# Front end of a streaming encoder layer: loads on SyncE's queue, x transposed tile by tile, row sums of squares on ScalarE

## What was changed

It touches the front end and renames or joins some semaphores elsewhere.

- SP issues every load. Its order is: x (four, a semaphore for each tile), the 13 transfers of rows, weight block 0, the wait for `xt`, `xt_keep`, blocks 1 and 2, `cache_conv`, `c_re`, `c_im`, `b_re`, `b_im`, block 3, the four router transfers, then the v blocks as before. ACT issues no load.
- PE transposes x tile by tile as each lands: 12 groups of four transposes, 128x384 in a bank. DVE copies groups 0 to 2 of a tile, ACT group 3.
- ACT squares the untransposed tile with a running sum (96x2048 to 96x1). 1/rms is made on 96x3. DVE multiplies the identity by it to a diagonal (three times 96x96), and PE spreads it over 128 partitions with three products with ones, in PSUM bank 5, from where DVE's `xn` instructions read it.
- DVE writes all four parts of `x_low`, in two pairs: xn groups 0 and 1, x_low 0 and 1, xn groups 2 and 3, x_low 2 and 3. POOL writes none.
- ACT: sqrt and the copy of `cv` now stand ahead of the high half of block 0, exp behind x_high. The transposes of `cache_conv` and ACT's copy of them move from before block 0 to behind block 3.
- `dt_rows` on DVE stands behind its copies and waits for all rows.

```diff
-            for b, s in enumerate(U_PLAN[:2]):
-                load(s, slots.use(s), cols(w_in, b * 256, 256), 256)
-            sp.wait_ge(sem("xt_act"), 4)
-            sp.wait_ge(sem("xt_dve"), 4)
-            sp.dma_start(xt_dram, at(XT, KD * N)).then_inc(sem("xt_out"), 16)
-            for b in (2, 3):
+            ...
+            load(U_PLAN[0], slots.use(U_PLAN[0]), cols(w_in, 0, 256), 256)
+            sp.wait_ge(sem("xt_act"), NT)
+            sp.wait_ge(sem("xt_dve"), 3 * NT)
+            sp.dma_start(xt_dram, at(XT, KD * N)).then_inc(sem("xt_keep"), 16)
+            for b in (1, 2):
                 load(U_PLAN[b], slots.use(U_PLAN[b]), cols(w_in, b * 256, 256), 256)
+            sp.dma_start(at(CACHE, DC, rows=PAD), i_["cache_conv"][0, 0]).then_inc(sem("bc_in"), 16)
+            for h, name in enumerate(("c_re", "c_im")):
+                ...
+            for h, name in enumerate(("b_re", "b_im")):
+                ...
+            load(U_PLAN[3], slots.use(U_PLAN[3]), cols(w_in, 3 * 256, 256), 256)
...
             low(w_high_uv, U_PLAN[0], 0)
-            po.wait_ge(sem("xt_out"), 16)
-            for g in range(2):
-                po.wait_ge(sem("x_high"), g + 1)
-                part = slice(g * 4 * N, (g + 1) * 4 * N)
-                po.tensor_tensor(x_low[:, part], at(XN, KD * N)[:, part], x_high[:, part], ALU.subtract).then_inc(sem("x_low0"), 1)
...
-            pe.wait_ge(sem("x_in"), 64)
+            for n in range(NT * 4):
+                j, g = divmod(n, 4)
+                if g == 0:
+                    pe.wait_ge(sem(f"tile_in{j}"), 32 if j == NT - 1 else 16)
+                ...
+                for c in range(4):
+                    last = pe.transpose(pb[:, g, c * TOK:(c + 1) * TOK], nat[:, j, 4 * g + c, :], ident[0:TOK, 0:TOK])
...
+            pe.wait_ge(sem("r_diag"), NT)
+            for j in range(NT):
+                last = mm(pb[:, 5, j * TOK:(j + 1) * TOK], ones[0:TOK, :], at(RDIAG, NT, TOK, rows=TOK)[:, j, :], True, True)
+            last.then_inc(sem("r_all"), 1)
...
+                act.activation(at(UT, D, rows=TOK), at(XNAT, NT, D, rows=TOK)[:, j, :], ACT.Square,
+                               accum_out=at(RROW, NT, rows=TOK)[:, j:j + 1]).then_inc(sem("sq1"), 1)
...
             for g in range(4):
+                for k in range(4 * g, 4 * g + 4):
+                    v.scalar_tensor_tensor(xn[:, k, :], xt[:, k, :], cv[:, c_mix + k:c_mix + k + 1], pb[:, 5, 0:N], ALU.mult, ALU.mult)\
+                        .then_inc(sem("xn_ready"), 1)
+                if g % 2 == 1:
+                    dve.wait_ge(sem("xt_keep"), 16)
+                    for gg in (g - 1, g):
+                        dve.wait_ge(sem("x_high"), gg + 1)
+                        part = slice(gg * 4 * N, (gg + 1) * 4 * N)
+                        v.tensor_tensor(x_low[:, part], at(XN, KD * N)[:, part], x_high[:, part], ALU.subtract).then_inc(sem("x_low"), 1)
```

More of the change, by code:

```diff
@@ new lines, in _ @@
+            sp.dma_start(at(LD, 2, rows=PAIRS), i_["log_dt"][0].rearrange("(r c) -> r c", c=2)).then_inc(sem("rows_in"), 16)
+            row(0, 0, "norm_mix_g")
+            row(0, 16, "norm_ffn_g")
+            row(0, 32, "conv_b")
+            row(0, 40, "conv_ln_g")
+            row(0, 48, "conv_ln_b")
+            row(0, 56, "d_skip")
+            row(0, 64, "lam_re")
+            row(0, 96, "lam_im")
+            row(1, 32, "state_ssm_re")
+            row(1, 64, "state_ssm_im")
+            cw = i_["conv_w"][0].rearrange("k (c p) -> (k c) p", p=P)
@@ new lines, in _ @@
+            for t in range(2):
+                sp.dma_start(at(ROWS + (2 + t) * P, P, rows=124), cw[124 * t:124 * t + 124, :]).then_inc(sem("rows_in"), 16)
+            load(U_PLAN[0], slots.use(U_PLAN[0]), cols(w_in, 0, 256), 256)
[3 more added lines that the diff above has]
+            for b in (1, 2):
+                load(U_PLAN[b], slots.use(U_PLAN[b]), cols(w_in, b * 256, 256), 256)
@@ L540, in _ @@
             last.then_inc(sem("cache_t"), 1)
[L542 to L551, removed]
             slots.loop(V_PLAN, 4)
@@ L850, in _ @@
[L850 to L858, removed]
@@ L866, in _ @@
-            for m in range(0, KD // 2, 2):
-                act.wait_ge(sem("xt_t"), m + 1)
-                act.activation(xt[:, 2 * m:2 * m + 2, :], pb[:, 0:2, 0:N], ACT.Copy).then_inc(sem("xt_act"), 1)
-            def squares(src, dst, n_ready, out):
-                for g in range(4):
-                    n_ready(g)
-                    act.activation(dst[:, 4 * g:4 * g + 4, :], src[:, 4 * g:4 * g + 4, :], ACT.Square).then_inc(out, 1)
-            def xt_ready(g):
-                act.wait_ge(sem("xt_act"), g + 1)
-                act.wait_ge(sem("xt_dve"), g + 1)
@@ L879, in _ @@
-            squares(xt, xn, xt_ready, sem("sq1"))
+            for j in range(NT):
+                act.wait_ge(sem("xt_t"), 4 * j + 4)
+                act.activation(xt[:, 12:16, j * TOK:(j + 1) * TOK], pb[:, 3, 0:4 * TOK].rearrange("p (k n) -> p k n", n=TOK), ACT.Copy)\
+                    .then_inc(sem("xt_act"), 1)
+                if j > 0:
+                    act.wait_ge(sem("sq1"), j)
+                act.activation(at(UT, D, rows=TOK), at(XNAT, NT, D, rows=TOK)[:, j, :], ACT.Square,
+                               accum_out=at(RROW, NT, rows=TOK)[:, j:j + 1]).then_inc(sem("sq1"), 1)
@@ L1180, in _ @@
-            dve.wait_ge(sem("sums_all"), 1)
-            r = root(pb[:, 5, 0:N], N, [at(SBT + n * N, N) for n in range(3)], 1.0 / D, sem("var"), (sem("root"), 1))
-            dve.wait_ge(sem("cv_out"), 1)
-            for k in range(KD):
-                v.scalar_tensor_tensor(xn[:, k, :], xt[:, k, :], cv[:, c_mix + k:c_mix + k + 1], r, ALU.mult, ALU.mult)\
-                    .then_inc(sem("xn_ready"), 1)
-            dve.wait_ge(sem("xt_out"), 16)
-            for g in range(2, 4):
-                dve.wait_ge(sem("x_high"), g + 1)
-                part = slice(g * 4 * N, (g + 1) * 4 * N)
-                v.tensor_tensor(x_low[:, part], at(XN, KD * N)[:, part], x_high[:, part], ALU.subtract).then_inc(sem("x_low1"), 1)
+            ss, vv, sd, t_ = (at(RROW + NT * n, NT, rows=TOK) for n in range(4))
@@ new lines, in _ @@
+            dve.wait_ge(sem("sq1"), NT)
+            v.tensor_scalar(vv, ss, 1.0 / D, EPS, ALU.mult, ALU.add).then_inc(sem("var"), 1)
+            dve.wait_ge(sem("var"), 1)
+            dve.wait_ge(sem("root"), 1)
+            chain(v.reciprocal(sd, sd))
+            chain(v.tensor_tensor(t_, sd, sd, ALU.mult))
+            chain(v.tensor_tensor(t_, t_, vv, ALU.mult))
+            chain(v.tensor_scalar(t_, t_, -0.5, 1.5, ALU.mult, ALU.add))
+            chain(v.tensor_tensor(sd, sd, t_, ALU.mult))
```

188 lines of the change are left out of this document (94 added, 94 removed).

## The program it belongs to

```python
def rmsnorm(x, g):
    r = lax.rsqrt(jnp.mean(xf * xf, axis=-1, keepdims=True) + EPS)
    return xf * r * g

xn = rmsnorm(x, norm_mix_g)
proj = xn @ w_in                 # (288, 2048) @ (2048, 7168): u | v_a | v_b | g_a | g_b
y_s, new_re, new_im = s5_scan(u, state, lam, log_dt, b, c, d_skip)
v = v_a * sigmoid(v_b)           # then a causal depthwise convolution, width 31
...                              # GLU, conv projection, w_out, residual, 32 experts, final norm
```

## Where the time went without the edit

| | us |
|---|---|
| median of 3 runs | 1591.19 |
| lowest, highest | 1588.74, 1599.97 |
| the profiled execution's own time | 1584.9 |
| its span | 1583.2 |
| PE busy in it | 1359.2 (86%) |
| DVE busy | 771.7 (49%) |
| POOL busy | 516.1 (33%) |
| ACT busy | 344.2 (22%) |

### Profiler output for the unedited kernel

How to read it: one execution, slowest core, us unless ns; L and a number is a source line. 1 busy time by engine, 2 the same in 40 slices (tenths; PEclk the granted TensorE clock), 3 DMA queues, 4 the chain that set the end, 5 groups by cost and what they waited for, 6 DMA issues and landing times.

```text
span 1583.2 us, 22965 instructions
## 1 busy us (share of the span) xinstructions
PE 1359.2 (86%) x9152; PEld 1148.1 (73%) x9152; DVE 771.7 (49%) x921; ACT 344.2 (22%) x478; POOL 516.1 (33%) x216
## 2 busy tenths in 40 slices
PE   0399998998889886798989986999999999999940
PEld 0299996665566564788989975978787887878840
DVE  0899205999999999347480345111111111111126
ACT  0433431111101111433223333111111111111113
POOL 0566753333213331667586724000000000000013
PEclk9999998997898788799999997999999999999975
DMA  9315552232322141145164550199999999999974
GB/s 209 113 57 159 172 172 77 85 96 92 106 72 87 53 159 53 58 157 205 61 215 136 172 216 18 52 406 417 399 414 409 409 412 409 420 421 411 387 226 116
DMA packets 119323, 328.87 MB, mean 208 GB/s; under 512 B 17670, under 2 KB 91966, under 8 KB 104344
## 3 DMA queue, kind: packets, MB, share of 16 engines
q1 hardware_dynamic: 102672, 319.30, 53.8%
q10 hardware_dynamic: 15943, 4.38, 1.4%
q0 software_dynamic: 672, 4.72, 1.2%
HBM read 316.28 MB, written 12.11 MB: 207 GB/s over the span
## 4 chain that ended last, share of the span: by engine, by line
PE 50%; DVE 17%; issue 14%; DMA 12%; ACTq 2%; POOL 2%; ACT 2%; DVEq 1%; SPq 0%; POOLq 0%
PE pb L464 48%; DMA weights<-in_w_exp_up 6%; DMA arena<-in_w_exp_up 5%; DVE arena L1359 3%; DVE arena L1306 3%; DVE arena L1305 3%; DVE arena L1320 1%; ACTq L854 1%; DMA arena<-slot_rows,arena 1%; POOL x_low L343 1%; PE pb L820 1%; DVEq L1357 1%; DVE arena L1622 1%; DVE arena L1630 0%; DMA slot_rows<-weights 0%
## 5 line engine op out<-in xcount | busy, mean ns | idle before, releaser
L464 PE MATMUL pb<-arena 128*64 128x256 f32 (+7 forms) x2528 | 351.7, 361 | 65.0 <-DVE arena L1328 35.3
L464 PE MATMUL pb<-arena,weights 128*128 128x288 f32 (+1 forms) x2048 | 389.1, 353 | 7.3 <-ACT arena L965 7.3
L464 PEld LDWEIGHTS pb<-arena,weights 128*128 128x128 f32 x2048 | 320.5, 197 | 81.4 <-issue 22.8
L464 PEld LDWEIGHTS pb<-arena 128*128 128x128 f32 (+5 forms) x2528 | 255.2, 172 | 154.3 <-DVE arena L1328 38.0
L330 POOL TENSOR_TENSOR w_low<-weights,w_high 128x2048 fp32r<-128x2048 f32 x40 | 194.2, 4872 | 118.3 <-ACT w_high L887 118.3
L416 POOL COPY arena<-arena 128x1024 f32 x31 | 32.4, 1046 | 480.7 <-PE pb L464 480.7
L1359 DVE SCALAR_TENSOR_TENSOR arena<-arena 128x318 f32<-128x318 f32 x232 | 164.3, 779 | 0.0
L330 POOL TENSOR_TENSOR w_low<-weights,w_high_uv 128x2048 fp32r<-128x2048 f32 x24 | 111.3, 4652 | 94.3 <-ACT w_high_uv L887 94.3
L464 PE MATMUL pb<-weights,arena 128*64 128x256 f32 x1024 | 116.0, 382 | 5.0 <-DMA weights<-in_w_exp_up 3.0
L1553 DVE TENSOR_SCALAR arena<-pb 128x512 f32 x32 | 22.2, 692 | 192.8 <-PE pb L464 192.8
L887 ACT ACTIVATE w_high<-weights 128x2048 fp32r<-128x2048 f32 x40 | 76.3, 1914 | 160.2 <-PE pb L464 66.5
(11 more groups left out here) (265 smaller groups left out, 1767.0 us busy)
## 6 DMA issues: line engine op xcount, KB each, us to landing
weights<-in_w_in SPq DMA_DIRECT2D x28, 2048.0 KB, 8.1
weights<-in_w_exp_gate SPq DMA_DIRECT2D x16, 2048.0 KB, 13.5
weights<-in_w_exp_up SPq DMA_DIRECT2D x16, 2048.0 KB, 17.8
weights<-in_w_exp_down SPq DMA_DIRECT2D x16, 2048.0 KB, 9.5
arena<-in_w_exp_gate SPq DMA_DIRECT2D x16, 2048.0 KB, 13.8
arena<-in_w_exp_up SPq DMA_DIRECT2D x16, 2048.0 KB, 18.3
arena<-in_w_exp_down SPq DMA_DIRECT2D x16, 2048.0 KB, 9.7
weights<-in_w_ssm_glu SPq DMA_DIRECT2D x8, 2048.0 KB, 7.7
```

The source lines that it names most:

```text
L464: return pe.matmul(out, lhsT, rhs, start=first, stop=last)
```

## A guess before measuring

PE bounds the v blocks, with DVE's preparation only 3.0 us from being the bound. Block 1's -42.5 shrinks to -27.4 at block 7: 1584.9 - 27.4 = 1557.5, with the 6.3 distance a median of 1564, range 1547 to 1578.

## On the chip

New time over old: 0.9756, so faster.

| | before | changed |
|---|---|---|
| median (us) | 1594.23 of 4 runs | 1555.55 of 4 runs |
| lowest, highest | 1588.74, 1599.97 | 1553.73, 1556.84 |
| profiled execution, its span | 1584.9, 1583.2 | 1555.8, 1553.8 |

The ratio is 0.9756, interval 0.9716 to 0.9796: faster, inside the predicted range, 8.5 us under the predicted 1564 (the forecast started from the first three runs of before, median 1591.19; the fourth took 1597.27). The two profiled spans differ by 29.4 us, where the sum said 27.4.

What follows compares the result with a forecast made beforehand.

Steps and rivals of the forecast that it cites:

- step 1: x and rows at the start: x landed at 13.3, sqrt done at 20.2, r there at 22, eight xn end at 25.5.
- 2 and 3: Block 0 landing at 21.4, POOL busy 23.3 to 32.7, PE's second pass at 35.5 instead of 78.3, -42.8 us.
- step 4: Start of DVE's preparation: at 41.8, 33.9 us earlier; its end moves by 36.3 because a 2.4 us lock is gone.
- 5: Block 1 begins at 48.8 instead of 91.3, -42.5 us; cache transposes behind block 3 hidden in PE's 1.07 us wait.
- step 8: The rest: c and b land at 46 to 50, needed by DVE at about 62; nothing charged; squares and sums hidden.
- bounds for block 0: Limits on block 0's landing: not before 18, and 25 at the slower 213 GB/s.
- Step 6: Block 7: PE alone 126.6, preparation ends 128.8, 3.3 us late, 9.2 more of POOL's lock, v products at 139.1.
- The rival without a stall: At block 7, preparation ends before POOL takes up the block, so neither lock nor restart: -42.5 us, 1549; chance 0.20.
- Step 7: PE's restart after standing 12.5 us before block 7: +2.1 and 0.4 us; block 7 in effect at 141.6, -27.4 us.
- The sum to the median: Whole kernel: profiled 1584.9 - 27.4 = 1557.5, plus the same 6.3 us distance to the median, giving 1564.
- Step 3: Weights and x_low: DVE's x_low meets POOL's second half until 32.7, two end at 35.4, PE's second pass at 35.5.

Runs made afterwards that it cites:

- e3: Changed kernel with DVE's first pair of v products moved into the preparation, ahead of the B and C part: median 1548.2 us, ratio 0.972 to the kernel before.
- e6: Changed kernel with POOL writing no low halves for blocks 1 to 11, ACT writing a plain copy there (results differ): median 1555.0 us, 2 runs.
- e2: Kernel before with only the loads moved to SP in the new order, cache transposes behind block 3: median 1566.4 us, ratio 0.984.
- e9: Six more runs of the changed kernel with x_low 0 and 1 written by POOL again: median 1560.9 us, ratio 0.982 to the kernel before.
- e11: Kernel before with three more DVE clearings of 128x2048 (5.4 us in all) inside the preparation: median 1598.7 us, ratio 1.004.
- e8: Changed kernel with x_low 0 and 1 written by POOL again, behind its two halves of block 0: 1548.9 us, 1 run.

## Review

### Why the prediction was right

By its steps, predicted and measured: 1, x 13.3 (13.5), sqrt done 20.2 (20.3). 2 and 3, block 0 landed 21.4 (21.9), POOL starts at 23.3 (23.94), second pass 35.5 (35.35). 4, preparation 41.8 (41.48). 5, block 1 at 48.8 (48.26), and the cache transposes did cost nothing (block 4 -42.5). 8, B and C at 46 to 50 (47.3). None of these is off by more than 0.7. One of step 1 is: r was to be there at 22, but PE's products for it only began at 22.11 and took 1.59 us, so `xn` began at 23.84, 1.8 late. It cost nothing, because DVE had to wait for POOL at `x_low` anyway, as step 8 had reckoned. One number of step 8 was off by 12 us on the harmless side: DVE needed B and C at 74, not at 62, since POOL's four halves in a row (18.32 us from 48.29) fell ahead of that place and not behind it. The bounds for block 0 (18 and 25) were wider than needed, and the 328 GB/s of the earlier trace rows was the right price for it to within 0.5 us.

**Step 6**, the one that decided: the preparation's own end 128.8 (129.2), block 7's two halves 9.2 (7.9), v products done at 139.1 (138.1). e3 shows that PE alone is at 126.6, e6 that lock is what makes 39.7 us of work last 95.6, e2, e9 and e11 that being late by a little costs 10 to 12 us. The rival without a stall was rightly kept apart by its own condition. e3 takes the wait away by another way, and its scan is 42.7 earlier than before's, where the rival said 42.5. e8, one part away from the changed kernel, meets the condition itself (preparation ended at 127.2, POOL at 130.12). That the preparation's end came within 0.4 us of the forecast was partly luck: I moved the end of the old one as it stood, lock included. Twelve halves of POOL lie ahead of block 7's as before, but they fall on other steps of DVE, and e8 and e9 differ by 12 us at the end with 1 us of phase. Beside that the shortfall of 3.3 us is small.

**Step 7**: the restart was mis-sized, 2.5 predicted, 1.4 measured (e3's scan is 13.1 earlier than the changed kernel's, its block 7 only 11.7). With the 1.0 in step 6 that is the 2.0 us between -27.4 and -29.4, to the rounding.

**The sum to the median** was the larger miss: some 6.5 of the 8.5 us. I carried the 6.3 us between the profiled execution and the median of before over to the changed kernel, as if it were noise of the chip. Nothing made it carry over: the profiled execution of before was among its fastest (eight of the 84 runs took less), and the changed kernel's first profiled execution (1555.8) stands at its median (1555.6). That is chance in which execution the profile caught. Part of the distance may be the kernel's own, runs of before that lost the race at block 7: the changed kernel loses it in both profiled executions, and its ten runs lie within 9.4 us. Then before's median has some of the cost in it that the changed kernel pays in those, and the difference of the medians, 31 to 39 us, is larger than the 29.4 of the traces. This is argued, not shown.

**The part that was misjudged without moving the sum** is `x_low` on DVE. Step 3 has the 4.7 us that DVE stands behind POOL's second half, and step 4 charges the preparation with it. What I didn't draw from it is that the part can cost on balance when the preparation is what decides: e8 without it won 8.3 us at the scan, e9 lost 3.6. Its value can't be given as one number as long as block 7 waits in one execution and not in another. Where neither kernel waits there (e3 at 221.4, e8 at 226.2) `x_low` on DVE is worth 4.8 us, the 4.85 of PE's second pass. No run has the v product in front and `x_low` on POOL.

### What to carry to other kernels

When a change brings one engine forward by more than another, work out who is then late at the next meeting point, and whether a lock or a queue turns being late by 1 us into 10: here 42.5 us of gain at block 4 became 30.8 at block 7. The way out was not to make the late engine faster but to move the one small instruction that the other waits for ahead of the long tail (13.1 us at the scan for moving two v products). And a spread of run times in two groups may be a race in the program: push it over the edge on purpose, and take the edge away, and see whether the groups follow. Take a profile of a run of the slow group too, which is missing here.

### What the runs showed of the hardware

- VectorE's instructions with two SBUF operands, and `tensor_scalar` on 128x512 f32, each wait for a whole instruction of POOL: four of 0.5 us take 10.3 beside two halves (e2, e8, e9, e11). When POOL has several in a row, one VectorE instruction gets through where one of POOL's ends and the next begins, seen from 128x32 to 128x512: the changed kernel's POOL runs four halves from 48.29 in 18.32 us, and the preparation moves by four products of 0.19 us in that time. Not every instruction waits: `xn` with an operand in PSUM took 0.436 us each beside POOL. "SBUF — State Buffer" of the Trainium skill, section "Who interferes with whom", says that `tensor_scalar` can contend as well, when it enters a two-port mode; the 10.3 against 2.0 us agree.
- The lock's price depends on phase, and so do whole kernels: two executions of one program, 1.03 us apart at block 4, ended the preparation 12 us apart (e8, e9).
- `b_im` landed 23.3 us after its issue on a queue of its own beside two weight loads, and 6.8 us after it in line behind them, with 3.20 us of issue instead of 18.39. I had held both possible. The company seems to be dear, and not the queue: `c_im`, of the same size, took 4.3 us on ACT's queue in the kernel before, issued at 30.80 when both weight loads had landed (29.8).
- A PE idle for 11.58 us took 3.79 us for its next pass instead of 2.28. Its granted clock was 0.50 (1.2 GHz) from 136 to 140 and 1.00 (2.4 GHz) from 142 on; without the wait (e3) it was 1.00 from 136 to 146.
